# Seven block products for eight in the gate and up projections of the first feed-forward half-step, with the token-block sums on GpSimd

**Trace summary.** How to read it: one execution, slowest core, us unless ns; L and a number is a source line. 1 busy time by engine, 2 the same in 40 slices (tenths; PEclk the granted TensorE clock), 3 DMA queues, 4 the chain that set the end, 5 groups by cost and what they waited for, 6 DMA issues and landing times.

```text
span 1353.5 us, 14168 instructions; the slowest of 8 cores (1341.9 to 1353.5 us)
## 1 busy us (share of the span) xinstructions
PE 1293.2 (96%) x6045; PEld 1076.5 (80%) x6045; DVE 597.8 (44%) x664; ACT 451.3 (33%) x489; POOL 307.5 (23%) x193
## 2 busy tenths in 40 slices
PE   6999999999999999999998998989999998999985
PEld 5788888888888888888887887878888887767764
DVE  3222222223131314131328819971144347999877
ACT  4321111111111112121212333710046657857663
POOL 3131212222121212130403333311154433000001
PEclk9999999999999999999998999999999999999997
DMA  7520201111110101010201111004122227898993
GB/s 234 171 94 16 78 31 63 35 60 49 45 63 32 63 31 62 31 62 32 78 16 47 49 64 62 32 32 147 56 77 93 94 82 233 287 332 282 345 312 134
DMA packets 29763, 139.10 MB, mean 103 GB/s; under 512 B 3830, under 2 KB 4214, under 8 KB 21124
## 3 DMA queue, kind: packets, MB, share of 16 engines
q1 hardware_dynamic: 28372, 132.34, 29.2%
q10 hardware_dynamic: 1328, 5.85, 1.5%
HBM read 137.61 MB, written 0.52 MB: 102 GB/s over the span
## 4 chain that ended last, share of the span: by engine, by line
PE 75%; DVE 14%; DMA 6%; ACT 3%; issue 1%; POOL 1%; ACTq 0%; SPq 0%; DVEq 0%
PE banks L356 21%; PE banks L357 21%; PE banks L358 21%; DMA own_weights<-in_w_own 4%; DVE x_transposed L327 3%; PE banks L350 2%; PE banks L963 2%; DVE mixer L789 2%; DVE segments L327 2%; PE banks L1016 1%; PE banks L1159 1%; PE banks L971 1%; PE banks L352 1%; DMA raw<-in_w_split 1%; ACT x_transposed L320 1%
## 5 line engine op out<-in xcount | busy, mean ns | idle before, releaser
L356 PE MATMUL banks<-x_transposed,segments 128*128 128x512 f32 (+1 forms) x928 | 361.0, 389 | 16.3 <-DVE x_transposed L404 10.7
L358 PE MATMUL banks<-x_transposed,segments 128*128 128x512 f32 (+1 forms) x928 | 359.5, 387 | 0.0
L357 PE MATMUL banks<-x_transposed,segments 128*128 128x512 f32 (+1 forms) x928 | 359.4, 387 | 0.0
L213 POOL TENSOR_TENSOR segments<-raw,segments 128x1024 fp32r<-128x1024 f32 x76 | 186.2, 2462 | 602.7 <-ACT segments L208 602.5
L356 PEld LDWEIGHTS banks<-x_transposed,segments 128*128 128x128 f32 x928 | 175.7, 189 | 52.1 <-issue 13.9
L358 PEld LDWEIGHTS banks<-x_transposed,segments 128*128 128x128 f32 x928 | 175.6, 189 | 35.6
L357 PEld LDWEIGHTS banks<-x_transposed,segments 128*128 128x128 f32 x928 | 175.8, 189 | 35.1
L512 DVE TENSOR_TENSOR ffn_work<-ffn_work,banks 128x512 f32<-128x512 f32 x44 | 30.2, 687 | 389.2 <-ACT ffn_work L431 389.2
L524 DVE SCALAR_TENSOR_TENSOR x_and_later<-banks,x_and_later 128x512 f32<-128x512 f32 x176 | 120.3, 689 | 93.1 <-PE banks L358 91.9
L431 ACT ACTIVATE ffn_work<-banks 128x512 f32<-128x512 f32 x44 | 26.3, 599 | 368.0 <-PE banks L358 368.0
L356 PE MATMUL banks<-ffn_segments,ffn_hidden 128*128 128x512 f32 x352 | 137.8, 391 | 0.0
(11 more groups left out here) (232 smaller groups left out, 1609.2 us busy)
## 6 DMA issues: line engine op xcount, KB each, us to landing
raw<-in_w_split SPq DMA_DIRECT2D x99, 512.0 KB, 3.3
mixer<-in_w_own SPq DMA_DIRECT2D x34, 1024.0 KB, 12.5
own_weights<-in_w_own SPq DMA_DIRECT2D x21, 1024.0 KB, 12.1
raw<-in_w_own SPq DMA_DIRECT2D x11, 1024.0 KB, 10.5
x_and_later<-in_x_t SPq DMA_DIRECT2D x8, 512.0 KB, 8.6
x_and_later<-in_x_nat ACTq DMA_DIRECT2D x1, 4096.0 KB, 18.8
mixer<-in_b_vb SPq DMA_DIRECT2D x2, 512.0 KB, 4.3
x_and_later<-in_ln_g SPq DMA_DIRECT2D x2, 512.0 KB, 18.0
```

Of the source, the lines that this page charges most:

```text
L213: nc.gpsimd.tensor_tensor(lo, raw[n % 2], hi, ALU.subtract).then_inc(w_split, 1)
L356: nc.tensor.matmul(ps, lh, rh, start=start, stop=False)
L357: nc.tensor.matmul(ps, lh, rl, start=False, stop=False)
L358: return nc.tensor.matmul(ps, ll, rh, start=False, stop=stop)
```

**Timings so far.**

| | us |
|---|---|
| runs of the kernel (3): lowest, median, highest | 1353.81, 1375.0, 1468.08 |
| the profiled execution | 1355.59 |
| span on its slowest core (core 5) | 1353.5 |
| the eight cores' spans | 1341.9 to 1353.5 |
| granted clock, mean of each core | 0.981 to 0.985 |

**Reference program.**

```python
def swiglu(x, wg, wu, wd):
    return (jax.nn.silu(x @ wg) * (x @ wu)) @ wd        # 1024 x 1024, hidden 2816

x = layer_norm(ALPHA * x + 0.5 * swiglu(x, ffn_wg[0, 0], ffn_wu[0, 0], ffn_wd[0, 0]), ln_g[0, 0], ln_b[0, 0])
mix = token_mix(x, ...)                                  # mLSTM and stick-breaking attention
x = layer_norm(ALPHA * x + mix, ...)
x = layer_norm(ALPHA * x + 0.5 * swiglu(x, ...second weights...), ...)
x = layer_norm(ALPHA * x + sigmoid(x @ w_pg + b) * (p @ w_p), ...)
```

**Modification.** Gate and up of each period are now computed for a 256 x 1024 by 1024 x 1024 block (two columns, all tokens) in the Strassen-Winograd form. Weights are cut in four quadrants A11, A12 (rows 0 to 511 and 512 to 1023 of the model width, column f = 0), A21, A22 (f = 1); the tokens in B11, B21 (first half), B12, B22 (second half). Seven products of 12 matmuls each take the place of eight:

- weight sums, VectorE, 512 elements wide, four for each matrix: S1 = A21 + A22, S2 = S1 - A11, S3 = A11 - A21, S4 = A12 - S2
- token sums, GpSimd, once, eight instructions 128 x 1024: T1 = B12 - B11, T3 = B22 - B12, T2 = T3 + B11, T4 = B21 - T2 (`t1_op`, `t3_op`, `t2_op`, `t4_op`)
- products A11 B11, A12 B21, S1 T1, S2 T2, S3 T3, S4 B22, A22 T4. Three banks hold one set (gate: 0 to 2, up: 3 to 5). S2 and S3 accumulate onto A11's bank, S4 onto S1's; ScalarE copies the bank away in between (`copy`, three in a set) and VectorE adds the rest (`combine`, four in a set)

So fourteen products, 168 matmuls, for 192 in a period; the down part keeps its 96. The sets are numbered s = 0 to 21 (even gate, odd up). Each product's weights are split on their own (14 casts and 14 subtractions of 512 elements in a period, for 4 of 1024 and 4 of 1024), into a ring of eight slots. Seven token operands are split at the start where before it was x itself: 14 casts and 14 subtractions of 128x1024 for eight of each. Down outputs go to banks 6, 7, 4, 5. The layer norm's weights are loaded after the last product, as their buffer is in use until then. x is not scaled by ALPHA ahead; the constant 0.5 / ALPHA and EPS / ALPHA ** 2 take this over. The order of the last period's down part is new, as is the start.

```diff
+        ORDER = [(s, j) for j in range(7) for s in range(2)]      # A11, A12, S1, S2, A22, S3, S4
+        for g in range(2, N_SETS, 2):
+            ORDER += [(g, A11), (g, A12)] + [(g - 1, S4)] * (g > 2) + [(g, j) for j in (S1, S2, A22, S3)]
+            ORDER += [(g + 1, A11), (g + 1, A12), (g, S4)] + [(g + 1, j) for j in (S1, S2, A22, S3)]
+        ORDER.append((N_SETS - 1, S4))
+        T_OPS = {S1: 0, S3: 4, S2: 6, A22: 6}
...
+        def b_hi(act, j, q):
+                act.wait_ge(sem("t_op"), T_OPS[j] + q + 1)
...
+        def slot_free(dve, s, j):
+            if at(s, j) >= 8:
+                dve.wait_ge(sem("f_mm"), at(s, j) - 7)
...
+        def ffn_pool(pool, beside):        # GpSimd's order at the start
+            a_lo(pool, 0, A11)
+            a_lo(pool, 1, A11)
+            a_lo(pool, 0, A12)
+            a_lo(pool, 1, A12)
+            beside()
+            a_lo(pool, 0, S1)
+            t1_op(pool, 0)
+            t1_op(pool, 1)
+            a_lo(pool, 1, S1)
+            t3_op(pool, 0)
+            t3_op(pool, 1)
+            t2_op(pool, 0)
+            t2_op(pool, 1)
+            t4_op(pool, 0)
+            t4_op(pool, 1)
+            a_lo(pool, 0, S2)
...
+            for j in range(7):             # TensorE
+                product(0, j)
+                product(1, j)
+            for i in range(1, FI):
+                g, u = 2 * i, 2 * i + 1
+                product(g, A11, A12)
+                if i > 1:
+                    product(g - 1, S4)
+                down(i - 1, 0)
+                down(i - 1, 1)
+                product(g, S1, S2, A22, S3)
+                product(u, A11, A12)
+                product(g, S4)
+                product(u, S1, S2, A22, S3)
+            product(N_SETS - 1, S4)
+            down(FI - 1, 0)
+            down(FI - 1, 1)
...
             for h in range(2):             # VectorE, last period
                 for tl in range(4):
                     evac(i, 8 * h + 2 * tl)
...
                 half_hook(h)               # h == 0: ln_centre(0)
-                if h == 0:
-                    gate(i, 3)
-                    after_gate()
...
-            ffn_tensor(pe, first_tiles)
+            ffn_tensor(pe)
+            first_tiles()
```

More of the change, by code:

```diff
@@ new lines, in build @@
+        N_SETS, N_PROD, N_SUMS = 2 * FI, 14 * FI, 8 * FI
+        A11, A12, S1, S2, A22, S3, S4 = range(7)
+        ORDER = [(s, j) for j in range(7) for s in range(2)]
[3 more added lines that the diff above has]
+        ORDER.append((N_SETS - 1, S4))
+        AT = {product: n for n, product in enumerate(ORDER)}
@@ new lines, in a_hi @@
+        def a_hi(act, s, *js):
+            for j in js:
+                n = at(s, j)
+                hi, _, plain = a_part(s, j)
+                if j in NEEDS:
+                    act.wait_ge(sem("f_sum"), sums(s, NEEDS[j]))
+                    src = plain
+                else:
+                    act.wait_ge(*fraw_in(s, 1 if j == A22 else 0))
+                    src = quads(s)[{A11: 0, A12: 1, A22: 3}[j]]
+                    if n >= 8:
+                        act.wait_ge(sem("f_mm"), n - 7)
+                nc.scalar.copy(hi, src).then_inc(sem("f_hi"), 1)
@@ new lines, in a_lo, with d_hi @@
+        def a_lo(pool, s, *js):
+            for j in js:
+                hi, lo, plain = a_part(s, j)
+                src = plain if j in NEEDS else quads(s)[{A11: 0, A12: 1, A22: 3}[j]]
+                pool.wait_ge(sem("f_hi"), at(s, j) + 1)
+                nc.gpsimd.tensor_tensor(lo, src, hi, ALU.subtract).then_inc(sem("f_split"), 1)
+        def d_hi(act, i, f):
+            act.wait_ge(sem("fd_in"), 16 * (2 * i + f + 1))
+            if i:
+                act.wait_ge(sem("f_down_done"), 16 * i)
+            else:
+                act.wait_ge(sem("f_sum"), sums(1, S3))
+                act.wait_ge(sem("f_split"), at(1, A22) + 1)
+            nc.scalar.copy(dseg[f][0], DRAW).then_inc(sem("fd_hi"), 1)
@@ new lines, in sum_3, with sum_4 @@
+        def sum_3(dve, s):
+            a11, _, a21, _ = quads(s)
+            slot_free(dve, s, S3)
+            nc.vector.tensor_tensor(a_part(s, S3)[2], a11, a21, ALU.subtract).then_inc(sem("f_sum"), 1)
+        def sum_4(dve, s):
+            a12 = quads(s)[1]
+            slot_free(dve, s, S4)
+            dve.wait_ge(sem("f_sum"), sums(s, S2))
+            nc.vector.tensor_tensor(a_part(s, S4)[2], a12, a_part(s, S2)[2], ALU.subtract).then_inc(sem("f_sum"), 1)
+        def start_vector(dve):
+            for j in (A11, A12):
+                b_lo(dve, j, 0)
+                b_lo(dve, j, 1)
+            sum_1_2(dve, 0)
+            combine(dve, 0, 0)
+            sum_1_2(dve, 1)
+            b_lo(dve, S1, 0)
+            b_lo(dve, S1, 1)
+            combine(dve, 1, 0)
+            sum_4(dve, 0)
+            sum_4(dve, 1)
+            b_lo(dve, S2, 0)
+            b_lo(dve, S2, 1)
+            b_lo(dve, S4, 0)
+            b_lo(dve, S4, 1)
+            b_lo(dve, A22, 0)
+            b_lo(dve, A22, 1)
+            sum_3(dve, 0)
+            sum_3(dve, 1)
+            b_lo(dve, S3, 0)
+            b_lo(dve, S3, 1)
+            hidden(dve, 0, 0)
+            hidden_lo(dve, 0, 0)
+            sum_1_2(dve, 2)
+            sum_3(dve, 2)
+            combine(dve, 0, 1)
+            combine(dve, 0, 2)
+            combine(dve, 1, 1)
+            combine(dve, 1, 2)
+            combine(dve, 0, 3)
+            hidden(dve, 0, 1)
+            hidden(dve, 0, 2)
+            hidden_lo(dve, 0, 1)
+            hidden_lo(dve, 0, 2)
@@ L1916, in _ @@
             start_vector(dve)
-            ffn_vector(dve, lambda tt, v: ln_stats(dve, tt, v), lambda h: ln_centre(dve, 0) if h == 0 else None,
-                       lambda: t_lo(dve, range(4)))
+            ffn_vector(dve, lambda tt, v: ln_stats(dve, tt, v), lambda h: ln_centre(dve, 0) if h == 0 else None)
+            t_lo(dve, range(4))
             t_lo(dve, range(4, 8))
```

564 lines of the change are left out of this document (397 added, 167 removed).

**Effect.** The edit saved 1.7% of the run time.

The changed kernel takes 1330.7 us in the median of four runs (1330.1 to 1331.6). The kernel before took 1352.9, 1353.8, 1375.0 and 1468.1 on the same chip, and the ratio, 0.983 with an interval of 0.981 to 0.986, goes by the first two, since the other two fell in a slower state that some executions of any of these kernels show. That is 1.7% less, where 2.2% was forecast, and within 2% of before. The profiled execution took 1330.4, 4.4 us above the forecast of 1326 and inside the range.

A forecast was written before the change was run, and what follows sets the result against it. The prediction took TensorE's number of matmuls as the bound: 59.8 us saved, less 19.8 at the start and 10.3 at the end, gives 29.7, so 1355.6 - 29.7 = 1325.9, taken as 1326 us; forecast 1316 to 1336, range 1306 to 1348.

The forecast's parts named there:

- The part removed: Gate and up products: 24 matmuls fewer in each of 11 periods, 264 x 0.2267 = 59.8 us saved if TensorE stays the bound.
- the middle: Middle periods: 264 matmuls, 59.8 us each, the other engines' work fits beside them, 0 stalls (bounds 0 and 2 us a period).
- The walk to the next A11: Tightest point of a middle period: GpSimd's low part ends at 57.1, the operand is wanted at 59.8, 2.7 us to spare.
- a stall in each period: Rival, middle periods: the 2.7 us margin is used up, 1 to 3 us in ten periods, 1336 to 1356 us; chance 0.28.
- the sum chain: Middle periods, VectorE's queue: a sum waiting for its slot holds everything behind it, including the combine on which the bank hangs.
- slower: Rival: VectorE and GpSimd come to set the period; chance 0.09 for over 1356 us, 0.06 for over 2% slower.
- The start, up to S2: First products: S1 from 28.6, GpSimd's token sums to 46.7, S2 from 50.1; the whole start was to lose 19.8 us.
- `sum_3(2)` stands ahead of `combine(0, 1)`: Start, VectorE's queue: the sum waits for the twelfth product, so S4 of set 0 starts at 70.1 instead of 68.5.
- the row at 20.74: Profile before: a two-input VectorE instruction took 3.06 us for 1.23, read as standing still until GpSimd had ended.
- The end: Last down part to value projection: TensorE idle about 10 us behind VectorE's norm, value projection at 45.0, loss 10.3 us.
- An instruction at a time in turn: VectorE and GpSimd: two-input work in SBUF adds up over both, alternating by instruction; instructions with a bank input are free of it.
- The page's rule: Skill's advice to put elementwise adds on VectorE; by it the eight token sums cost 19.2 us on GpSimd, 9.8 on VectorE.

The follow-up runs named there:

- e4: Changed kernel with the eight token sums cut to 8 columns, products taking parts of x itself (gate and up then wrong): 1318.0 us, 0.974 of the kernel before.
- e2: Changed kernel with VectorE's combines of sets 0 and 1 put ahead of the weight sums of set 2 at the start: 1328.0 us, 0.980 of the kernel before.
- e3: Changed kernel with the norm of tiles 0 to 3 moved behind the evacuations and statistics of tiles 4 to 7 on VectorE: 1331.3 us, 0.984 of the kernel before.
- e8: Changed kernel with the second norm step of tiles 2 and 3 moved from VectorE to ScalarE and GpSimd: 0.991 of the kernel before, on a chip of less clock.
- e1: Changed kernel with its eight token sums on VectorE in place of GpSimd: 1327.7 us, 0.981 of the kernel before.
- b2: b1 with T4 moved behind the sums that S4 needs and T2's casts waiting for T2's sums alone: 1320.3 us, 0.975 of the kernel before.
- e5: e1 with VectorE waiting, behind T2's low parts, for GpSimd's low parts of S2 of both sets: 0.986 at down(0, 0), chip of less clock.
- e6: e1 and e2 together, with ScalarE's casts of S2's weights ahead of the tokens' casts: 0.983 of the kernel before, on a chip of less clock.
- b3: b2 with e5's wait on VectorE: 0.983 (0.976 to 0.991) of the kernel before, on a chip of its own.
- b1: e6 and e8 together, against the changed kernel: 1314.6 us, 0.971 of the kernel before.

**Why the prediction was right, and where it missed.**

**The part removed and the middle: right, to the tenth.** 0.2267 us a matmul, a period of 59.9 us, TensorE busy 594.7 of 595 us. The walk to the next A11 held: no wait over 0.2 us stands between 90 and 676 on any core, so the rival "a stall in each period" (0.28) is out, and with it the sum chain of "slower".

**The start, up to S2: right in its chain on GpSimd.** S1 was forecast at 28.6 and came at 29.33, the sums' end at 46.7 and came at 46.24, S2 at 50.1 and came at 49.75. e4 confirms what the trace of before couldn't show: the wait is that for the token sums. S3 of set 1 ended at 68.4 (68.5 forecast). A small step in between was missed: S1's products ran to 37.0 and not to 34.3, as TensorE went on at 0.43 a matmul behind its wait of 4.75 us; the forecast reckoned with that at the first product and behind S2's wait, but not here. TensorE's idle time before S2 is 12.78 us for 15.8. It cost nothing, since S2 hangs on GpSimd.

**The failed step: "`sum_3(2)` stands ahead of `combine(0, 1)`".** The prediction saw the place and priced it at 1.6 us, S4 at 70.1 for 68.5. It was 4.69 us, S4 at 73.06. The wait that it named, for the twelfth product, was not the one that held: that product ended at 68.4, and `sum_3(2)` began only at 70.62. The two VectorE sums there have both inputs in SBUF and themselves fall under the rule of turns that the prediction had worked out from the row at 20.74; GpSimd's low parts were at work beside them, and they took 2.63 and 1.74 us. I had counted `sum_3(2)` at its undisturbed length and the sum ahead of it as done. Behind the idle time that they made, the granted clock was 0.51, so that the 48 matmuls up to down(0, 0) took 86.28 - 73.06 = 13.2 us and not 10.9. The term was 19.8 and measures 25.2: 3.0 more hold, 2.3 more slow clock. e2 gives some 6 back by order alone.

**The end: right in mechanism, 0.8 short.** Start of down, evacuations, norm, an idle time of 10.38 us (10 forecast), 45.8 for 45.0 us in all. e3 and e8 show that VectorE's chain and not the order sets it. The forecast left out that TensorE goes on slowly behind its idle time: from 708.16 ten matmuls run at 0.43 us each, and VectorE's evacuation of 713.33 waits 1.45 us for them.

**Turns.** "An instruction at a time in turn" was right for the eight sums in the changed kernel and not in general. e1 and b2 show GpSimd shut out for 8.7 and 11.3 us by a VectorE that works without a gap. In the changed kernel no subtraction of 512 elements takes over 2.3 us in the first 90 us on any core, so the mistake cost nothing here; in e1 it cost 5.6 us at S2, which e5's wait gives back.

**The page's rule.** The prediction set GpSimd's 19.2 us for the sums beside 9.8 on VectorE. The rows say 20.0 us (5.14 + 4.71 + 5.53 + 4.64); in e1 a pair takes 2.35 on VectorE. The Trainium skill, "GPSIMD Engine Reference", section 4.1, has elementwise adds put on VectorE; by that rule alone e1 should have been clearly better, and by medians it was 2.0 to 3.7 us better at down(0, 0). With the order of e6, which lets GpSimd's subtractions through, the rule holds: if the two add up, some 6 to 8 of its 14.2 us are the moved sums with the order of the casts, and the rest is e2's order.

The miss adds up: 5.4 at the start and 0.8 at the end, less 1.4 behind the value projection and 0.4 outside the span (1.7 us for 2.1), is 4.4, what the profiled execution took over 1326. The 1.8 that offset it come from no step of the forecast: that part is luck. The chance of 0.45 for more than 2% faster was next to the line, and the 5.4 us missed at the start put the kernel on its other side.

**What to carry to other kernels.**

Before moving work between VectorE and GpSimd, list which instructions on each have two SBUF inputs and lie next to each other in time: their durations are no properties of the instructions there, and a long gapless run on VectorE can cost a waiting GpSimd instruction the whole run. Look at all cores before you trust one, as the same program took turns on three of them and not on five. An instruction that frees a bank or feeds the next matmul belongs ahead of any sum that is only wanted later; a stop of 4.7 us was paid again here with 2.3 us of slow clock. A block scheme that saves matmuls pays where it reaches steady state, 59.8 us here; look for its cost in the first set and the last, where nothing covers it.

**What the runs showed of the hardware.**

- **GpSimd shut out.** Two subtractions of 128x512 took 3.48 us on core 0 and 12.51 on core 2 of one execution of b2. A wait added on VectorE cut them from 9.90 to 4.17 us (e1, e5), and a gap of 1.63 us in its queue to 2.49 (e6). A start 0.2 us behind VectorE's led to the one on some cores and to the other on others (b2, b3), so what decides is open.
- **Turns.** A VectorE sum of 0.69 us took 2.63 beside GpSimd; one with a bank as an input kept its 0.67 to 0.69 there. On core 5 of b2 the engines took turns though VectorE's run had no gap there either.
- **A short stop costs clock.** After 4.69 us without a matmul the granted clock was 0.51 for 5 us, against 1.00 in the middle: the 1.2 GHz level of the two.
- **The clock differs under the same full load.** From 100 to 640 us TensorE is busy throughout and was granted 1.00 on all eight cores of the changed kernel's profile, 0.96 to 0.97 on all eight of e8's. In b3's, from 75 to 650, it was 1.00 on cores 0 to 3 and 0.96 on cores 4 to 7. The kernel before took 1376.8 us on e8's chip for 1354.1 and 1355.5 on those of e1 and b1, so small differences between kernels are to be read on one chip.
